# Two filler steps instead of five behind the first products of a recurrence half

**Profiler page.** The page is one execution under the profiler, slowest core; times in us unless marked ns, Lnnn a source line. Parts: engine busy times, 40 slices in busy tenths (PEclk is TensorE's granted clock), DMA queues, the critical chain, the costliest instruction groups (busy, mean ns, idle before and its releaser), DMA issues.

```text
span 4075.9 us, 45005 instructions
## 1 busy us (share of the span) xinstructions
PE 3818.7 (94%) x18388; PEld 3016.4 (74%) x18388; DVE 1931.5 (47%) x3345; ACT 1370.3 (34%) x2512; POOL 339.1 (8%) x355
## 2 busy tenths in 40 slices
PE   8989999799899999898889799999999999999999
PEld 6878787556686788787755577777877777777887
DVE  5353445323456444535333366564954455444432
ACT  4232322233324332323233333433233344443322
POOL 2111101000022101111000032000000000000000
PEclk9999999999899999999999899999999999999999
DMA  3111111111122111111111022452333323234443
GB/s 141 52 52 52 59 47 61 42 52 52 52 93 75 63 52 63 52 52 52 44 50 61 22 93 78 140 135 104 123 105 105 132 101 109 97 113 142 142 137 114
DMA packets 88301, 337.48 MB, mean 83 GB/s; under 512 B 25504, under 2 KB 25888, under 8 KB 55200
## 3 DMA queue, kind: packets, MB, share of 16 engines
q1 hardware_dynamic: 88096, 334.61, 24.7%
HBM read 303.12 MB, written 31.46 MB: 82 GB/s over the span
## 4 chain that ended last, share of the span: by engine, by line
PE 82%; DVE 12%; ACT 4%; DMA 1%; issue 1%; SPq 0%; DVEq 0%; ACTq 0%
PE bank L150 81%; DVE weights_lo L158 2%; DVE mix L158 2%; PE bank L153 1%; ACT weights_hi L191 1%; DVE mix L175 1%; DVE t L175 1%; DVE c_powers L158 1%; DVE carried L166 1%; ACT L191 0%; DVE abd L166 0%; ACT mix L191 0%; DMA ld_bc<-in_bc 0%; ACT carried L191 0%; DVE diff L158 0%
## 5 line engine op out<-in xcount | busy, mean ns | idle before, releaser
L150 PE MATMUL bank<-xhi,weights_hi 128*128 128x512 f32 x3072 | 1294.2, 421 | 64.0 <-DVE weights_lo L158 25.0
L150 PE MATMUL bank<-xhi,weights_lo 128*128 128x512 f32 x3072 | 1212.7, 395 | 0.0
L158 DVE TENSOR_TENSOR weights_lo<-weights,weights_hi 128x512 fp32r<-128x512 f32 x976 | 688.0, 709 | 1101.7 <-ACT weights_hi L191 1097.8
L150 PE MATMUL bank<-xlo,weights_hi 128*128 128x512 f32 x3072 | 1209.3, 394 | 0.0
L191 ACT ACTIVATE weights_hi<-weights 128x512 fp32r<-128x512 f32 x976 | 608.6, 627 | 1186.8 <-PE bank L150 1183.6
L150 PEld LDWEIGHTS bank<-xhi,weights_hi 128*128 128x128 f32 x3072 | 587.1, 191 | 201.4 <-issue 65.2
L150 PEld LDWEIGHTS bank<-xhi,weights_lo 128*128 128x128 f32 x3072 | 582.7, 190 | 130.0
L150 PEld LDWEIGHTS bank<-xlo,weights_hi 128*128 128x128 f32 x3072 | 586.2, 191 | 103.7 <-issue 8.7
L150 PEld LDWEIGHTS bank<-mix 128*128 128x128 f32 x1792 | 233.4, 192 | 44.9 <-ACT mix L191 18.1
L150 PE MATMUL bank<-mix 128*128 128x128 f32 x1792 | 239.1, 277 | 21.4 <-ACT mix L191 13.5
L158 DVE TENSOR_TENSOR mix<-mix,bank 128x512 f32<-128x512 f32 x232 | 158.5, 684 | 153.4 <-PE bank L150 152.0
(11 more groups left out here) (386 smaller groups left out, 4231.2 us busy)
## 6 DMA issues: line engine op xcount, KB each, us to landing
weights<-in_wide SPq DMA_DIRECT2D x244, 1024.0 KB, 4.9
small_w<-in_narrow SPq DMA_DIRECT2D x10, 1024.0 KB, 4.8
spill<-cos SPq DMA_DIRECT2D x36, 256.0 KB, 2.0
spill<-sin SPq DMA_DIRECT2D x36, 256.0 KB, 2.0
head<-spill SPq DMA_DIRECT2D x32, 256.0 KB, 3.7
gate<-spill SPq DMA_DIRECT2D x32, 256.0 KB, 2.7
x_scratch<-mix SPq DMA_DIRECT2D x16, 256.0 KB, 5.6
ld_bc<-in_bc SPq DMA_DIRECT2D x16, 256.0 KB, 3.0
```

The lines of the kernel that those rows point to most:

```text
L150: return Nothing() if self.e is None else self.e.matmul(o, lhsT, rhs, start=start, stop=stop)
L158: return Nothing() if self.e is None else self.e.tensor_tensor(o, a, b, op)
```

**Timings so far.**

| what | value |
| --- | --- |
| median of three runs | 4075.93 us |
| profiled execution, own time | 4077.65 us |
| its span | 4075.9 us |
| PE busy | 3818.7 us (94%) |
| DVE, ACT, POOL busy | 1931.5, 1370.3, 339.1 us |
| share of the chain that ended last | PE 82%, DVE 12%, ACT 4% |
| granted TensorE clock, mean | 0.973 of full speed |

**Task.**

```python
for l in range(DEPTH):                      # DEPTH = 2
    u = x @ w_in[l]
    (cb, cc, ch, cg, cq, ckv, kpe, mg, rcols, rg) = _split(u, IN_SIZES)
    y_conv = _short_conv_branch(cb, cc, ch, cg, conv_w[l])
    y_mla = _mla_branch(cq, ckv, kpe, mg, ...)
    y_rwkv = _rwkv7_branch(rcols, rg, ...)
    mix = jnp.concatenate([y_conv, y_mla, y_rwkv], axis=-1)
    x = _layer_norm(DEEPNORM_ALPHA * x + mix @ w_out[l], ln_g[l], ln_b[l])

def step(state, inp):                       # _rwkv7_scan, 512 steps per head
    r_t, w_t, k_t, v_t, a_t, b_t = inp
    sa = jnp.einsum('bhvk,bhk->bhv', state, a_t)
    state = (state * w_t[:, :, None, :] + sa[..., None] * b_t[:, :, None, :]
             + v_t[..., None] * k_t[:, :, None, :])
    return state, jnp.einsum('bhvk,bhk->bhv', state, r_t)
```

**Change tried.** In each half, TensorE does no wide step behind L, AK and RB; it keeps those behind LT and RK. The other four engines drop the same three steps at their own places, so that all keep one count: a half asks for 25 or 24 steps. The computation is the same.

```diff
--- before.py
+++ after.py
@@ -963,7 +963,7 @@
                 for half in range(2):
                     u = l, j, half
                     meet_before(Q, *u)
-                    weave(Q, 5)
+                    weave(Q, 2)
                     m3 = [P, HC, P]
                     Q.wait_ge(VR.after("LT", *u))
                     Q.tt(XT, LT, bc(level1T, m3, 1), MUL).then_inc(*GR.step())
@@ -1039,7 +1039,7 @@
                 next(tail, None)
                 weave(Y, 4)
                 for half in range(2):
-                    weave(Y, 5 + 14 + 5)
+                    weave(Y, 2 + 14 + 5)
                     for c in range(HC * half, HC * half + HC):
                         if c < NC - 1:
                             weave(Y)
@@ -1099,7 +1099,7 @@
             u = l, j, half
             cs = range(half * HC, half * HC + HC)
 
-            def batch(reader, name, pairs, *after, width=P):
+            def batch(reader, name, pairs, *after, width=P, beside=1):
 
                 b, freed = side.take(reader, *name)
                 T.wait_ge(freed)
@@ -1110,7 +1110,7 @@
                     lhsT, rhs = pairs(i, c)
                     m = T.mm(v3[:, i, :], lhsT, rhs, True, True)
                 m.then_inc(*PR.step(*name))
-                weave(T)
+                weave(T, beside)
 
             if half == 0:
                 b, freed = side.take(VR, "bonus", l, j)
@@ -1127,10 +1127,10 @@
                     t = T.tr(b.rearrange("p (a b) -> p a b", b=P)[:, i, :], m[:, i, :], ident)
                 t.then_inc(*PR.step(name, *u))
             batch(VR, ("LT", *u), lambda i, c: (bbd[:, i, :], abd[:, i, :]))
-            batch(VR, ("L", *u), lambda i, c: (abd[:, i, :], bbd[:, i, :]))
-            batch(VR, ("AK", *u), lambda i, c: (kbd[:, i, :], abd[:, i, :]))
+            batch(VR, ("L", *u), lambda i, c: (abd[:, i, :], bbd[:, i, :]), beside=0)
+            batch(VR, ("AK", *u), lambda i, c: (kbd[:, i, :], abd[:, i, :]), beside=0)
             rch = rr.rearrange("p (a b) -> p a b", b=C)
-            batch(VR, ("RB", *u), lambda i, c: (bbd[:, i, :], rch[:, c, :]), GR.after("r", l, j), width=C)
+            batch(VR, ("RB", *u), lambda i, c: (bbd[:, i, :], rch[:, c, :]), GR.after("r", l, j), width=C, beside=0)
             batch(VR, ("RK", *u), lambda i, c: (kbd[:, i, :], rch[:, c, :]), width=C)
             for m in LEVELS:
                 batch(SR, ("Z", *u, m), lambda i, c: (LM[:, i, :], XT[:, i, :]),
@@ -1286,11 +1286,8 @@
             V.wait_ge(GR.after("masks", l))
             weave(V)
             V.tt(LT, bank("LT"), bc(strictT, m3, 1), MUL).then_inc(*VR.step("LT", *u))
-            weave(V)
             V.tt(Lm, bank("L"), bc(strict, m3, 1), MUL).then_inc(*VR.step("L", *u))
-            weave(V)
             V.tt(AK, bank("AK"), bc(strictT, m3, 1), MUL).then_inc(*VR.step("AK", *u))
-            weave(V)
             V.tt(RB, bank("RB", C), bc(inclT, [P, HC, C], 1), MUL).then_inc(*VR.step("RB", *u))
             weave(V)
             V.tt(RK, bank("RK", C), bc(inclT, [P, HC, C], 1), MUL).then_inc(*VR.step("RK", *u))
@@ -1425,7 +1422,7 @@
 
             for name, o in (("atok", atok), ("ktok", ktok), ("vtok", vtok)):
                 E.act(o, bank(name), ACT.Copy).then_inc(*SR.step(name, *u))
-            weave(E, 5)
+            weave(E, 2)
             for m in LEVELS:
                 weave(E)
                 E.act(ZT, bank("Z", m), ACT.Copy).then_inc(*SR.step("Z", *u, m))
```

**Effect.** New time over old: 0.9926, so faster.

The changed kernel takes 4047.18 us (median of four runs, 4043.09 to 4049.73), against 4076.97 us before (four runs); the ratio is 0.9926, interval 0.9908 to 0.9943.

A forecast was written before the change was run, and what follows sets the result against it. TensorE was taken to bound the kernel; about 10.3 us won per layer less 2.4 us of waits at the heads, net 8 us per layer and 16 us for two, gave 4060 us, range 4048 to 4071.

The forecast's parts named there:

- The mechanism: Last half and norm of each layer: 24 steps moved there from earlier places hide waits, about 10.3 us per layer.
- 5.4 us of gaps in the last half: Second part of a layer's last half: TensorE waits of 0.69, 0.78, 0.61 and three of about 0.4 us, all hidden.
- the price at the head of each half: LT to Z shrinks from 11.4 to about 7.1 us; waits near 0.6 us in four halves, 2.4 us per layer.
- no gain was forecast in the first seven halves: Halves ahead of a layer's last: no gain named; the net 8 us per layer counts last half, norm and heads.
- The norm: Behind the last half: eight steps cover waits of 0.69 and 1.45 us and take 2.8 us off the 7.64.
- The other side: Chain LT, mask, Z late by 2 us in all sixteen halves: 32 us lost, 4087 us; chance of slower 0.06.

**Why the prediction was wrong.**

**The mechanism was right, and it is the main cause.** The prediction said that the steps would only move, from places where they weren't needed into a last half and a norm that stood bare. With 21 steps of a layer put back ahead of the last half, and all else as changed, the kernel took 4070.55 us instead of 4047.18: so 23.4 us of the 29.8 us are the filled last half and norm. Some 2 us of the 23.4 are that kernel's own, as its last stretches were 0.9 and 1.1 us longer than before the change. In the traces 29.0 us of work went into a stretch that grew by 17.6 us, so 11.4 us were hidden in each layer.

The prediction had 10.3 us per layer, and it is near in part by luck. It counted 5.4 us of gaps in the last half, three of them at about 0.4 us; those three are 0.06 to 0.07 us in the trace of the kernel before, and the others add up to 4.2 us. It also had the last wait of the norm fall by 2.8 us, and it fell by 1.6. The marked waits that went are then some 8.2 us, and the other 3.2 us of the 11.4 stand in no marked wait. Products that wait one for the other follow each other by 1.93 us in the kernel before (742.73 to 744.66 us), of which the profile calls 0.78 us idle; two products back to back follow by 0.89 us in the changed one (675.07 to 675.96 us). By this one pair a wait costs about 0.26 us more than its idle time (1.93 - 0.89 - 0.78).

**The first step that failed is the price at the head of each half.** Z, the first product of the inverse, needs a mask that GpSimd makes from LT and L, the half's first products. The prediction said that Z would come 7.1 us after LT and the mask, ready 6.4 us after LT before the change, later in second halves because of a weight split in front of VectorE's LT, with waits of 0.6 us in four halves of a layer, 4.8 us in all. The split did go where it was expected (674.20 us, in front of LT), but Z came 7.23 us and the mask 6.92 us after LT, so Z didn't wait. It put VectorE's LT 0.90 us later (it ended 2.68 us after LT's start on TensorE, and 1.78 us before the change), where the 0.6 us of waits had asked for 1.3. The second of GpSimd's three operations took 1.28 us instead of 1.67, and with it the mask came only 0.50 us later. VectorE's split and LT took 0.69 and 0.68 us. The Trainium skill, VectorE: DVE Perf Modes, "The TRN2 errata — SBUF-src ops pay a fixed extra latency per instruction", gives 691 ns for an fp32 `tensor_tensor` of 512 columns, and this trace agrees with 0.68 to 0.69 us.

**The second step that failed: no gain was forecast in the first seven halves, and there was one.** The term was put at nothing without a reason. The kernel with short heads and a bare last half is 5.8 us faster than before (ratio 0.9985, interval 0.9976 to 0.9994). In the traces of the two kernels the seven halves shrank by 6.2 and 2.8 us beyond the steps that left them. The waits of over 0.15 us ahead of the last half fall from 43.5 to 40.1 us per layer. Every small product stands against other steps of the list now, so splits, convolution tails and evictions meet in other places: the waits of 2.92, 4.21 and 2.01 us for an addition to XT or X are gone in the first layer, and one of 2.97 us for GT, one of 4.21 us in front of U stand in their place. The granted clock isn't the reason: the seven halves of the two layers ran 58 us at 1.2 GHz in both kernels. The convolution tails, the last four VectorE operations of a convolution item, have a part: without them the kernel before takes 4051.6 us and the changed one 4024.49, 27.1 us apart instead of 29.8, and the waits of the seven halves differ by 1.3 us per layer instead of 3.4. By that they are some 2 to 4 us of the gain; what remains has no cause that a run isolates, and differences of that size lie within the intervals.

By the run with the steps put back, the forecast and its misses add up as follows: 15.8 us forecast, 4.8 us of waits at the heads that didn't come, 2.8 us more from the last half and norm, and 6.4 us in the other halves make the 29.8 us. By the stretches of the traces the last two are 2.2 and 9.0 us, with 0.8 us lost elsewhere.

**The norm.** The prediction had two steps take 2.8 us off the wait of 7.64 us in front of the product behind the norm; it is 6.01 us, so 1.6 us came off. The chain of waits of the changed kernel behind the second norm product shows why:

```profile
742.12 0.70 DVE mix L163
...
742.84 0.63 ACT mix L191
743.47 0.53 ACT weights_hi L191
744.00 0.02 issue
744.03 0.69 DVE weights_lo L158
744.72 3.27 DVE mix L175
```

Every second step brings a weight split, and on ScalarE and VectorE one stands between the root (`ACT mix`) and the reciprocal (`DVE mix L175`), 1.2 us on the very chain that the steps were to cover. From the second norm product to the end of the wait it is 9.79 us now and 8.76 us before.

**The other side** didn't come: a late mask in all sixteen halves, 4087 us, was the rival, and no Z waited for one. A version that took its steps from another place was slower. With 16 steps of a layer taken from in front of the first halves instead, where in three of the four pairs of heads TensorE already waits 5.8 to 6.4 us for VectorE, the last half was filled as well, and the kernel took 4089.53 us, 13 us more than before. TensorE's waits in front of the first halves grew by 9.2 us per layer there, and the granted clock of the kernel was 0.967 to 0.969 instead of 0.972 to 0.974; no run tells the two apart.

**What to carry to other kernels.**

Count where a list of filler work ends, not only how much of it there is. A step that hides nothing where it stands is worth moving to a place that is bare; here 21 steps of 1.38 us hid 11.4 us in each of two layers without any work saved. Take the steps from where the next product's operands are ready with time to spare, and check the chain that this shortens (here mask to Z, 0.31 us left); steps taken from a place with waits made this kernel 13 us slower. And a filler isn't free on the other engines: where its preparation queues ahead of the chain that is to be covered, it gives back part of what it hides, here 1.0 us at the norm.

**What the runs showed that was not expected.**

The four last VectorE operations of the eight convolution items take 2.7 us an item, 22 us together. Leaving them out made the kernel before 24.7 us faster and the changed one 22.7 us, although VectorE is under half busy (47%). In the recurrence of each layer the waits of PE over 0.15 us fell by 8.2 us (57.5 us became 49.3 us), and PE's busy time fell from 3818.7 to 3807.1 us for the same products, at a granted clock of 0.976 instead of 0.973. Of the difference in span, 26.1 us, 6.4 us lie in the stretches behind the two recurrences (2641.9 us became 2635.6), where the two kernels have the same instructions; by the clock records the time at 1.2 GHz there fell from 156 to 134 us. So not all of the 24.7 us was spent on the tails themselves. Also, dropping the four steps in front of each first half gave TensorE less work to hide behind but brought forward what LT waits for on VectorE: the wait at LT fell from 5.78 us (6.38 in the third j) to 3.05 us.
